# State-only tiles from transposed rows, gate products by one exponential on VectorE, and another order of the first MLPs

## The diff under test

- The rows of the state-only tiles come in transposed (128 features by 512 rows for each of 8 blocks), in two 1 MB loads a tile. VectorE multiplies them by the norm's gain into bf16, ScalarE squares them in place, and 8 f32 matmuls a tile with a matrix of ones sum the squares over the features and leave the sum on every partition. ScalarE makes the reciprocal root of it (rstd), and VectorE multiplies it into the projection where it evicts it. No TensorE transposes are left in these tiles.
- In all tiles, the input factor sqrt(1-a^2) * i * x is made as exp(0.5*ln(1-a^2) - ln(1+e^-i)) * x: one exponential, with its two products and the product of the output gate on VectorE, none on GpSimd. The first step of the width-4 convolution moves from VectorE to ScalarE.
- The sample tile's MLP has a lower priority, and M0's up-projection doesn't wait for it; M0's down-projection does. The 16 projection chunks are written back after M0's last projection, by ScalarE's queue. The rows 128 to 511 of M1 give up their buffers after the first norm and are loaded again. The squares of S's hidden layer all go to GpSimd.
- Some estimates of the scheduler change.

Renamed views (h_ap, strides of stat and hT), sizes of pools and estimates alone are left out here:

```diff
--- before.py
+++ after.py
+    def has(self, n, keep):
+        if len(self.free) < n + keep:
+            return False
+        return not (self.strict and n == 2) or any(b + 1 in self.free for b in self.free)
 
...
-    MARGIN = 15.0
+    OVER = {"act": 0.08, "dve": 0.06}
+    MARGIN = 20.0
...
-            land = at + (mb * 5.2 if pool == "cv" else mb * 3.6 * self._share(ch, at) + 3.0)
+            land = at + (mb * 5.8 if pool == "cv" else mb * 3.6 * self._share(ch, at) + 3.0)
...
-    xp, xl, xs = din("xp", [2048, D]), din("xl", [2048, D]), din("xs", [256, D])
+    xp, xl, xs = din("xp", [2048, D]), din("xl", [4, 128, 4096]), din("xs", [256, D])
...
 
         def g_back(oc):
             ap, bufs = first[oc]
-            yield DMA("sp", wscr[oc], ap, bufs, [scr_b[oc]], "wb", 0.26)
+            yield tok("projM0", 20)
+            yield DMA("act", wscr[oc], ap, bufs, [scr_b[oc]], "wb", 0.26)
...
+            yield MSET("pool", onesf, 1.0, [ones_b])
...
-            yield tok("xl1")
+            yield tok("rsL3")
...
-                for j in range(t.J):
+                for u in range(2 if t.lean else 0):
+                    ks = yield get(P_x, 2)
+                    yield DMA("act", xsl[:, ks[0] * D:(ks[0] + 2) * D], t.src[t.row0 // 512, :, u * 2048:(u + 1) * 2048], [],
+                              [xsl_b[k] for k in ks], "x", 1.04)
+                    t.xs[u] = ks
+                    W.mark("x" + t.name)
+                for j in range(0 if t.lean else t.J):
                     k, = yield get(P_x)
                     yield DMA("act", xap(k), t.src[t.row0 + j * 128:t.row0 + (j + 1) * 128, :], [], [xsl_b[k]], "x", 0.52)
                     t.xs[j] = k
                     W.mark("x" + t.name)
-                if t is Ls[0]:
...
+                for j in range(1 if t is Ms[1] else t.J, t.J):
+                    k, = yield get(P_x)
+                    yield DMA("act", xap(k), t.src[t.row0 + j * 128:t.row0 + (j + 1) * 128, :], [], [xsl_b[k]], "x", 0.52)
+                    t.xs[j] = k
+                    W.mark("again%d" % j)
...
-            if lean:
+            if t is Ms[1] and j > 0 and not second:
                 W.put(P_x, [k])
...
+        def g_normL(t):
+            (t.rs,) = yield get(P_rs)
+            (b,) = yield get(P_bank)
+            hT = hTs[t.h1]
+            for u in range(2):
+                yield tok("x" + t.name, u + 1)
+                ks = t.xs[u]
+                bufs = [xsl_b[k] for k in ks]
+                for i in range(4):
+                    kc = 4 * u + i
+                    yield TS("dve", 0.45, hT[:, kc * 512:(kc + 1) * 512], xsl[:, ks[0] * D + i * 512:ks[0] * D + (i + 1) * 512],
+                             g1t[:, kc:kc + 1], None, ALU.mult, None, [bufs[i // 2], par_b], [hT_b[t.h1]])
+                for i in range(2):
+                    yield ACT(1.0, xap(ks[i]), xap(ks[i]), AF.Square, [bufs[i]], [bufs[i]])
+                    yield PE(2 * 1.2, [lambda e, i=i, hf=hf, u=u, ks=ks, b=b: e.matmul(
+                        out=bank_ap(b), lhsT=onesf, rhs=xap(ks[i])[:, hf * 512:(hf + 1) * 512],
+                        start=(u == 0 and i == 0 and hf == 0), stop=(u == 1 and i == 1 and hf == 1)) for hf in range(2)],
+                        [bufs[i], ones_b], [bank_b[b]])
+                W.put(P_x, ks)
+            for j in range(4):
+                W.mark("h1" + t.name)
+            rs_ap, rs_bf = rstd[:, t.rs * 512:(t.rs + 1) * 512], rstd_b[t.rs]
+            yield ACT(0.7, rs_ap, bank_ap(b), AF.Ln, [bank_b[b], cst_b], [rs_bf], scale=1.0 / D, bias=cst[:, 1:2])
+            W.put(P_bank, [b])
+            yield ACT(0.6, rs_ap, rs_ap, AF.Exp, [rs_bf], [rs_bf], scale=-0.5)
+            W.mark("rs" + t.name)
...
-                for j in range(t.J):
+                if t.lean:
+                    W.spawn(g_normL(t), t.prio)
+                for j in range(0 if t.lean else t.J):
                     yield tok("x" + t.name, j + 1)
...
-                    (t.h2,) = yield get(P_hT)
+                    if t is Ss:
+                        t.h2 = t.h1
+                    else:
+                        (t.h2,) = yield get(P_hT)
...
-            W.put(P_hT, [t.h1])
+            if t is not Ss:
+                W.put(P_hT, [t.h1])
+            if t.lean:
+                yield tok("ev" + t.name, t.nproj)
+                W.put(P_rs, [t.rs])
...
-            yield CP("dve", 0.68 * f, xb3[:, :, 3:3 + L], v3(bank_ap(b, N), Sq), [bank_b[b]], [xbb])
+            if t.lean:
+                yield tok("rs" + t.name)
+                yield TT("dve", 0.66, T["xb"][:, 3:515], bank_ap(b), rstd[:, t.rs * 512:(t.rs + 1) * 512], ALU.mult,
+                         [bank_b[b], rstd_b[t.rs]], [xbb])
+                W.mark("ev" + t.name)
+            else:
+                yield CP("dve", 0.65 * f, xb3[:, :, 3:3 + L], v3(bank_ap(b, N), Sq), [bank_b[b]], [xbb])
             W.put(P_bank, [b])
             xc = T["xc"][:, 0:N]
             xc3 = v3(xc, Sq)
-            yield TS("dve", 0.9 * f, xc3, xb3[:, :, 0:L], lcw[:, c:c + 1], lcb[:, c:c + 1], ALU.mult, ALU.add, [xbb, par_b], [T["b_xc"]])
+            yield ACT(0.66 * f, xc3, xb3[:, :, 0:L], AF.Identity, [xbb, par_b], [T["b_xc"]], scale=lcw[:, c:c + 1], bias=lcb[:, c:c + 1])
             for kk in range(1, 4):
-                yield STT(0.86 * f, xc3, xb3[:, :, kk:kk + L], lcw[:, 4 * kk + c:4 * kk + c + 1], xc3, ALU.mult, ALU.add,
+                yield STT(0.7 * f, xc3, xb3[:, :, kk:kk + L], lcw[:, 4 * kk + c:4 * kk + c + 1], xc3, ALU.mult, ALU.add,
                           [xbb, par_b, T["b_xc"]], [T["b_xc"]])
-            yield CP("dve", 0.7 * f, T["xcb"][:, 0:N], xc, [T["b_xc"]], [T["b_xcb"]])
+            yield CP("dve", 0.4 * f, T["xcb"][:, 0:N], xc, [T["b_xc"]], [T["b_xcb"]])
...
-            sig3 = T["rig"][:].rearrange("p (s l) -> p s l", s=3)[:, 0:nsig, 0:N]
-            sbufs = [T["b_r"], T["b_i"]] + ([] if t.lean else [T["b_x2"]])
-            yield ACT((0.28 + nsig * 0.43) * f, sig3, sig3, AF.Ln, sbufs + [cst_b], sbufs, bias=cst[:, 0:1])
-            yield ACT((0.19 + nsig * 0.43) * f, sig3, sig3, AF.Exp, sbufs, sbufs, scale=-1.0)
...
+            yield ACT((0.19 + (nsig - 1) * 0.43) * f, sig3[:, 1:nsig, 0:N], sig3[:, 1:nsig, 0:N], AF.Exp, sbufs[1:], sbufs[1:], scale=-1.0)
+            yield ACT(0.69 * f, a, r, AF.Exp, [T["b_r"], der_b], [T["b_a"]], scale=nsp[:, c:c + 1])
...
-            yield TT("pool", 1.3 * f, i_, i_, xc, ALU.mult, [T["b_i"], T["b_xc"]], [T["b_i"]])
             yield ACT(0.7 * f, om, om, AF.Ln, [omb, cst_b], [omb], scale=-1.0, bias=cst[:, 0:1])
-            yield ACT(0.61 * f, om, om, AF.Exp, [omb], [omb], scale=0.5)
-            yield TT("pool", 1.3 * f, i_, om, i_, ALU.mult, [omb, T["b_i"]], [T["b_i"]])
+            yield STT(0.7 * f, i_, om, 0.5, i_, ALU.mult, ALU.subtract, [omb, T["b_i"]], [T["b_i"]])
+            yield ACT(0.61 * f, i_, i_, AF.Exp, [T["b_i"]], [T["b_i"]])
+            yield TT("dve", 0.66 * f, i_, i_, xc, ALU.mult, [T["b_i"], T["b_xc"]], [T["b_i"]])
             if not t.lean:
                 gl = T["gl"][:, 0:N]
-                yield TT("pool", 1.25 * f, gl, gl, x2, ALU.mult, [T["b_gl"], T["b_x2"]], [T["b_gl"]])
+                yield TT("dve", 0.66 * f, gl, gl, x2, ALU.mult, [T["b_gl"], T["b_x2"]], [T["b_gl"]])
...
                 (ks,) = yield get(P_stat)
-                tmp = stat[:, 4 * ks:4 * ks + 2]
-                yield CP("act", 0.25, tmp, bank_ap(bC, 2), [bank_b[bC]], [stat_b[ks]])
+                tmp = stat[:, 3 * ks:3 * ks + 2]
+                if c == 0:
+                    yield tok("rs" + t.name)
+                rs2 = rstd[:, t.rs * 512 + 510:t.rs * 512 + 512]
+                yield TT("dve", 0.25, tmp, bank_ap(bC, 2), rs2, ALU.mult, [bank_b[bC], rstd_b[t.rs]], [stat_b[ks]])
                 W.put(P_bank, [bC])
+                yield TT("dve", 0.25, tmp, tmp, rs2, ALU.mult, [stat_b[ks], rstd_b[t.rs]], [stat_b[ks]])
+                W.mark("ev" + t.name)
+                W.mark("ev" + t.name)
...
         def g_res(t, j, bs):
+            if t is Ms[1] and j > 0:
+                yield tok("again%d" % j)
...
-            eng = "dve" if fc % 2 == 0 else "pool"
+            eng = "dve" if fc % 2 == 0 and t is not Ss else "pool"
...
-            if prev is not None:
+            if prev is not None and t is not Ms[0]:
...
             W.put(P_hT, [t.h2])
+            if t is Ms[0]:
+                yield tok("mlpS")
...
-            W.spawn(g_mlp(t, prev, 0, 0), 100 + chain.index(t))
+            W.spawn(g_mlp(t, prev, 0, 0), 200 if t is Ss else 100 + chain.index(t))
...
-            "xl": f(x_prompt[s, 0:2048]),
+            "xl": f(x_prompt[s, 0:2048].reshape(4, 512, 8, 128).transpose(0, 3, 2, 1).reshape(4, 128, 4096)),
```

More of the change, by code:

```diff
@@ L159, in __init__ @@
         self.free = list(items)
+        self.strict = False
+    def has(self, n, keep):
+        if len(self.free) < n + keep:
+            return False
```

(45 more changed lines are left out.)

9 lines of the change are left out of this document (5 added, 4 removed).

## The program it belongs to

```python
D_MODEL, D_CONV, D_LRU, D_FF, LRU_C = 1024, 512, 512, 4096, 8.0

def hybrid_layer(x, ...):
    hn = rms_norm(x, norm1_g)                  # x * rsqrt(mean(x*x) + eps) * g
    g_b, g_c, x_a, x_l, g_l = split(hn @ w_in) # five times 512 columns
    c_a = causal_depthwise_conv(g_c * x_a, conv_a_buf, conv_a_w)     # width 3
    out_a = g_b * c_a
    c_l = causal_depthwise_conv(x_l, lru_buf, lru_conv_w)            # width 4
    out_b = rg_lru(c_l + lru_conv_b, h0, ...) * gelu(g_l)
    x = x + concat([out_a, out_b]) @ w_out
    hm = rms_norm(x, norm2_g)
    return x + square(relu(hm @ w_up)) @ w_down       # then a last rms_norm

def rg_lru(x, h0, ...):
    r = sigmoid(x @ wa + ba)                   # 8 blocks of 64x64
    i = sigmoid(x @ wx + bx)
    log_a = -LRU_C * r * softplus(a_param)
    a = exp(log_a)
    b = sqrt(1 - exp(2 * log_a)) * (i * x)     # factor 1 at a stream's first row
    h[t] = a[t] * h[t-1] + b[t]
```

## Baseline

| | |
|---|---|
| median of 3 runs (lowest to highest) | 989.72 us (986.54 to 1103.14) |
| the profiled execution: its time, its span on the slowest core | 982.99 us, 981.4 us |
| spans of the 8 cores, mean granted TensorE clock | 972.5 to 981.4 us, 0.926 to 0.935 |
| busy share: TensorE, VectorE, ScalarE, GpSimd | 85%, 52%, 45%, 32% |
| chain of waits, largest shares | TensorE 70%, DMA 17%, issue 5%, VectorE 4% |
| DMA | 158.16 MB, mean 161 GB/s |

### One profiled run, no edit

How to read it: one execution, slowest core, us unless ns; L and a number is a source line. 1 busy time by engine, 2 the same in 40 slices (tenths; PEclk the granted TensorE clock), 3 DMA queues, 4 the chain that set the end, 5 groups by cost and what they waited for, 6 DMA issues and landing times.

```text
span 981.4 us, 14902 instructions; the slowest of 8 cores (972.5 to 981.4 us)
## 1 busy us (share of the span) xinstructions
PE 830.9 (85%) x4200; PEld 403.6 (41%) x4200; DVE 509.1 (52%) x693; ACT 442.9 (45%) x816; POOL 309.8 (32%) x454
## 2 busy tenths in 40 slices
PE   1454656465779998999999999999999999999994
PEld 0232432234445444444444444444444444444441
DVE  2767987455677652675513476651446746041021
ACT  3377867436468333583203549320446722053011
POOL 4155566134456103174001316300332720032000
PEclk9866777577799999999999999999999999999997
DMA  8999999998994568455155955515674415575521
GB/s 205 240 255 195 115 141 138 136 182 156 146 179 131 170 197 286 129 152 150 62 149 153 312 148 145 155 58 150 225 237 142 139 35 185 157 236 152 152 84 64
DMA packets 71537, 158.16 MB, mean 161 GB/s; under 512 B 9120, under 2 KB 9248, under 8 KB 70432
## 3 DMA queue, kind: packets, MB, share of 16 engines
q1 hardware_dynamic: 57888, 104.94, 36.2%
q0 software_dynamic: 8240, 33.82, 22.0%
q10 hardware_dynamic: 5328, 18.43, 6.3%
HBM read 166.80 MB, written 31.52 MB: 202 GB/s over the span
## 4 chain that ended last, share of the span: by engine, by line
PE 70%; DMA 17%; issue 5%; DVE 4%; ACT 3%; POOL 1%; ACTq 0%; DVEq 0%; POOLq 0%; SPq 0%
PE ps L887 22%; PE ps L909 22%; PE ps L651 11%; DMA sb_ring<-wscr 6%; PE ps L841 6%; DMA sb_xsl<-xp 5%; PE ps L647 5%; DMA sb_xsl<-xs 3%; PE ps L902 2%; ACT sb_t_rig L483 2%; DMA sb_xsl<-xl 2%; PE ps L613 1%; PE ps L716 1%; DVE sb_t_xc L494 1%; DMA yp<-sb_xsl 1%
## 5 line engine op out<-in xcount | busy, mean ns | idle before, releaser
L483 ACT ACTIVATE sb_junk<-sb_xsl 128x1024 bf16<-128x1024 f32 x70 | 73.6, 1052 | 294.6 <-DVE sb_xsl L486 239.1
L887 PE MATMUL ps<-sb_hT,sb_ring 128*128 128x512 bf16 (+1 forms) x800 | 158.8, 355 | 26.3 <-DMA sb_ring<-wscr 24.0
L486 POOL TENSOR_TENSOR sb_uT<-sb_rl 128x512 bf16<-128x512 bf16 x64 | 71.9, 1123 | 330.2 <-ACT sb_stat L483 243.2
L483 ACT ACTIVATE sb_rl<-ps 128x512 bf16<-128x512 f32 (+1 forms) x160 | 88.1, 551 | 119.5 <-PE ps L887 98.7
L486 DVE TENSOR_TENSOR sb_xsl<-ps,sb_xsl 128x512 f32<-128x512 f32 (+1 forms) x55 | 44.9, 851 | 166.8 <-PE ps L909 115.6
L887 PEld LDWEIGHTS ps<-sb_hT,sb_ring 128*128 128x128 bf16 x800 | 79.2, 101 | 100.6 <-issue 31.4
L887 PE MATMUL ps<-sb_hT,sb_uS 128*128 128x512 bf16 x480 | 107.5, 382 | 0.0
L909 PE MATMUL ps<-sb_uS,sb_uT 128*128 128x512 bf16 x480 | 107.0, 379 | 0.0
L909 PE MATMUL ps<-sb_ring,sb_uT 128*128 128x512 bf16 x416 | 93.2, 379 | 0.0
L494 DVE SCALAR_TENSOR_TENSOR sb_t_xc<-sb_t_xb,sb_par,sb_t_xc 128x512 f32<-128x512 f32 (+1 forms) x108 | 87.0, 820 | 1.6
L486 DVE TENSOR_TENSOR sb_uT<-sb_rl 128x512 bf16<-128x512 bf16 x64 | 32.0, 501 | 94.5 <-ACT sb_rl L483 77.7
(11 more groups left out here) (89 smaller groups left out, 1092.6 us busy)
## 6 DMA issues: line engine op xcount, KB each, us to landing
sb_ring<-wscr SPq DMA_DIRECT2D x220, 256.0 KB, 2.8
sb_uS<-wscr SPq DMA_DIRECT2D x160, 256.0 KB, 2.6
wscr<-wall POOLq DMA_DIRECT2D x64, 256.0 KB, 19.5
sb_xsl<-xl ACTq DMA_DIRECT2D x16, 512.0 KB, 25.7
sb_xsl<-xp ACTq DMA_DIRECT2D x16, 512.0 KB, 9.3
yp<-sb_xsl POOLq DMA_DIRECT2D x16, 512.0 KB, 6.1
sb_uT<-wall POOLq DMA_DIRECT2D x16, 256.0 KB, 38.5
wscr<-sb_uT SPq DMA_DIRECT2D x16, 256.0 KB, 10.8
```

The source lines that it names most:

```text
L483: return OP("act", dur, lambda e: e.activation(out=out, in_=in_, func=func, **kw), rd_, wr_)
L486: return OP(eng, dur, lambda e: e.tensor_tensor(out=out, in0=in0, in1=in1, op=op), rd_, wr_)
L887: lambda e, kc=kc: e.matmul(out=bank_ap(b, N), lhsT=slot[:, kc * 128:(kc + 1) * 128], rhs=h2[:, kc * 512:kc * 512 + N], start=(kc == 0), s ...
```

## On the chip

The kernel now needs 1.2% less time.

With the change the kernel took 975.5 us (median of 4 runs, 974.65 to 976.99), before it 988.47 us: a ratio of 0.9877, 95% interval 0.9851 to 0.9903. So it is faster, by 1.2%. The profiled execution took 975.16 us, the span of its slowest core was 973.6 us.

What follows compares the result with a forecast made beforehand. TensorE was taken to bound the kernel from 500 us on, with gains only before about 330 us, where it waits. 990 - 15 - 17 + 5 = 963 us, range 934 to 998 us.

Steps and rivals of the forecast that it cites:

- the direction: Whole kernel: faster by over 2% at chance 0.55, within 2% at 0.29, slower at 0.16.
- Nothing behind 500 us moves: From 500 us on: TensorE is busy throughout at full clock, so relieving VectorE, ScalarE or GpSimd shortens nothing.
- 15 us in the stages before M0, from a lighter VectorE and shorter chains: First 330 us: VectorE some 10 us lighter and shorter chains between engines gain 15 us.
- the 10 us forecast: First 330 us: VectorE loses 32 us of work, gets 13 us of scalings and the gate products; some 10 us lighter.
- 17 us from M0's up-projection ahead of the sample tile's MLP: 200 to 250 us and a like stretch behind: twice the TensorE work per arriving weight chunk fills idle time, gaining 17 us.
- the 27 us forecast: Whole kernel: 15 and 17 us gained less 5 us charged, from 990 to 963 us.
- 5 us for the f32 matmuls: Before about 330 us: 32 f32 matmuls with ones take 15 to 59 us, mostly in idle time; 5 us charged.
- 16 write-backs move behind the loads: Chain in the first 330 us: 16 write-backs move behind the load of xp; no time given.
- The rival that the prediction named: Before M0: f32 matmuls precede projections at low clock, late write-backs hold first up-projection's outputs; 1012 us; slower 0.16.
- The load of xp (the prompt tiles' rows) that stays in the chain, 24.7 us: Chain in the first 330 us: the 24.7 us wait on one load of xp remains after the change.

## Afterwards

### Why the prediction had the direction and twice the size

**Main cause.** The change is faster because two parts of it meet: its gate part (one exponential, the products on VectorE, the convolution's first step on ScalarE) shortens the stages before the first prompt tile M0, and its new estimates of the scheduler give TensorE an order whose weight loads have landed. The kernel before with the gate part and three of the estimates alone (a later landing of the weight chunks that a DMA converts, a larger margin behind it, a small overlap of operations) took 966.8 us (ratio 0.9783), more gain than the whole change (0.9877). Either half fails by itself where it was tried: the gate part without the estimates took 991.8 us (1.004), and the whole change without the gate part 1001.2 us (1.0092). With the gate part alone TensorE reached the sample tile's up-projection 40 us sooner than before, but the loads of its weights, read back from the converted copy in device memory, lay among a crowd of converting DMAs: the first four took 32.7 to 42.8 us from issue to landing. TensorE stood 46.0 us in such waits, with gate matmuls of the state-only tiles behind, and M0's output projection started at 336 to 345 us over the cores, later than before (326 to 333 us). The longer estimate of a conversion spaces the conversions out when the program is built: issued at nearly the same time, the first load then landed after 6.8 us and the fourth after 32.3 us, the waits were 27.6 us, and M0's output projection started at 296 to 312 us. That the spacing and not another effect of the three estimates makes the difference is read from the traces: none of the three was tried by itself. Nor were all three tried on the kernel before without the gate part, so that they do most of it alone isn't ruled out by a run. It is unlikely: the whole change without the gate part has them, with conversions landing after 7.1 us (median) and ring waits of 19.6 us, and is slower than before; less what the write-backs' queue (0.0075) and the transposed rows (0.0043 to 0.0083) cost in the whole change, its 1.0092 leaves 0.993 to 0.997, an estimate that takes the parts to add up and leaves aside that some estimates of single operations no longer fit in that build.

**What limits the gain to 1.2%.** The rest of the change gives back about 9 us of the 22 (0.9877 against 0.9783). The part that was found is the 20 write-backs of the projection's weights, which the change issues late and by ScalarE's queue: 16 of them held ScalarE for 22.6 us in front of M0's gates and TensorE for 31.4 us; issued by GpSimd instead, the wait was 9.9 us and the time 971.8 us (0.9802). So some 7 us of the 9 are this queue; the wait was longer than what it cost, since waits for weight loads (24.7 us, and 8.5 us in M1's projection) end last once it is gone. With the write-backs early and by SyncE, as before the change, a single execution took 968.05 us, 0.977 of the kernel before; by that one the write-backs are all of the 9 us.

Point by point:

- *Nothing behind 500 us moves.* Nearly right: nothing is won there, and some 4 us are lost, with TensorE busy 395.3 of the 400 us from 500 to 900 us against 399.3 before.
- *15 us in the stages before M0, from a lighter VectorE and shorter chains.* The place was right, the carrier only in part. VectorE's busy time in the first 330 us fell from 220.7 to 216.1 us, less than the 10 us forecast. Undoing the gate part cost 21 us inside the change. Undoing the transposed rows cost nothing (970.1 us without them, 975.5 us with them): they take evictions and scalings from VectorE but bring 32 f32 matmuls, and what they save on VectorE bought no time that can be measured; without them the write-backs, which come behind M0's last projection, began 10 to 12 us sooner (median over the cores). Two of the products put back on GpSimd left the time as it was (973.1 us), but with a wait in front of M0's output projection of 13.8 to 21.0 us over the cores instead of 26.9 to 32.0 us, behind stages that were some 4 us longer. So which piece of the gate part carries it (the products' engine, the saved exponential, the convolution's step on ScalarE) stays open.
- *17 us from M0's up-projection ahead of the sample tile's MLP.* This is the step that failed, 17 of the 27 us forecast. With the old order put back the kernel took 974.65 us, against 975.5 us. The prediction took a priority for an order: the scheduler takes what can start first, and the sample tile's up-projection can start long before M0's, so it still comes first (158 us against after 330 us in the trace of after) and uses each chunk for 256 columns as before. Taken out of the sum, 15 and 5 us give 980 us, and the measured 975.5 us lies beyond it.
- *5 us for the f32 matmuls.* They take 0.86 us each at full clock, so 27.5 us in all, and 37.7 us as clocked here; how much of it fell into idle time no run shows by itself. The two builds without the transposed rows were 8 and 4 us quicker by their ratios, the second with overlapping intervals, so nothing speaks against the size.
- *16 write-backs move behind the loads.* It was told as a relief and had no term in the sum. On the new queue it was the largest single wait of the kernel. The rival that the prediction named, late write-backs holding the first up-projection's outputs, had the right instruction and the wrong victim: they held ScalarE's gates.
- *The load of xp (the prompt tiles' rows) that stays in the chain, 24.7 us.* It didn't stay. Of the loads of xp issued from 100 to 200 us, six landed after 24.6 us before and four after 6.0 us with the change (medians), and up to 330 us the chain's longer pieces hold none of them. The conversions that share the DMA engines with these loads, and what their spacing does, weren't priced.
- *The estimates* weren't in the sum at all, the list of the change told them as "some estimates". Without them the gate part gained nothing (991.8 us), with three of them it gained 22 us. So the direction was in part luck: of two terms that nobody priced, the estimates gave more than the late write-backs took.

### What to carry to other kernels

A faster stage pays only if what it then meets is there: an in-order engine that comes early to a load that lands late stands there, with ready work behind it. Background transfers that are issued ahead of need can lengthen the load that is needed now (the first one here from 6.8 to 32.7 us); space them out, and where a program is ordered by estimates, treat an estimate that paces transfers as part of a change. A priority among such tasks isn't an order; read from the instruction list what in fact comes first. A burst of DMA issues on a compute engine's queue is work of that engine (22.6 us here): put it where nothing that ends last stands behind it. And where one long wait can grow or shrink, an equal total doesn't show that a part costs nothing: compare the stages in front of the wait.

### What the runs showed of the hardware

- Issuing a DMA on ScalarE took 0.34 us for one by itself and 1.4 us on average in the burst of 16 (22.58 us; 17.3 to 23.0 us over the cores); on GpSimd's queue the same 16 took 8.7 us in three bursts. The Trainium skill (DMA: Bandwidth & Descriptors, section "Issuing engines are not separate DMA queues") says that the time a sequencer takes to initiate a DMA is usually small beside the transfer; the trace agrees for each (1.4 us beside 18.9 us from issue to landing), but the 16 together held ScalarE for 22.6 us.
- An f32 matmul of 128x128 by 512 columns appears as two instructions and took 0.86 us at full clock, eight bf16 ones of that size 1.73 us, so it costs four bf16 ones; where the granted clock was 0.50 (the 1.2 GHz level), two of them took 3.75 us instead of 1.72 us. The chain that ended last of after (start, us, what):

```profile
101.27 3.75 PE ps L665 x4
...
107.61 1.72 PE ps L665 x4
```

  Each of these lines is two matmuls. The Trainium skill (FP8 and Floating Point Precision, section "TensorE Precision Notes") says that true FP32 takes 4 passes through the array; the trace agrees.
- VectorE's three-operand step over 128x512 f32 took 862 ns on average before, with three products on GpSimd, and 764 ns after, with none of them; the scan 1476 and 1293 ns. The Trainium skill (GPSIMD Engine Reference, section "Specifications") has GpSimd share its SBUF interfaces with VectorE, in contention with VectorE instructions of two SBUF inputs; the traces agree. It isn't every instruction that slows: in the first 330 us the step's median over its two widths (512 and 256 columns) is 745 ns in both kernels, and its longest 1795 ns before and 1114 ns after. With two of the three products back on GpSimd the step took 775 ns and the scan 1416 ns; what this slowdown is worth in the whole time no run shows by itself.
